# Reordering VectorE, ScalarE and the loads at the two transitions of a fast-matrix-product feed-forward block

**Trace summary.** How to read it: one execution, slowest core, us unless ns; L and a number is a source line. 1 busy time by engine, 2 the same in 40 slices (tenths; PEclk the granted TensorE clock), 3 DMA queues, 4 the chain that set the end, 5 groups by cost and what they waited for, 6 DMA issues and landing times. The chain is left out here.

```text
span 2528.3 us, 35724 instructions
## 1 busy us (share of the span) xinstructions
PE 2433.0 (96%) x13107; PEld 1931.4 (76%) x13107; DVE 1499.7 (59%) x2193; ACT 1051.6 (42%) x2024; POOL 1050.0 (42%) x818
## 2 busy tenths in 40 slices
PE   7999899999999999999999998899999999999998
PEld 6788456878888887887788877764787888888787
DVE  3231653585554567883563235568258888888777
ACT  3200663453333334464233244368255444444444
POOL 4343127165554542331455553253434454453321
PEclk9999999999999999999999999999999999999999
DMA  4110113213323359871111200000411332337975
GB/s 138 46 49 21 51 34 134 100 42 109 116 90 103 120 190 332 284 264 51 51 47 50 55 18 2 3 17 1 166 67 59 115 111 88 111 111 253 326 262 216
DMA packets 165489, 278.30 MB, mean 110 GB/s; under 512 B 16597, under 2 KB 64960, under 8 KB 165320
## 3 DMA queue, kind: packets, MB, share of 16 engines
q1 hardware_dynamic: 160384, 259.15, 30.6%
q10 hardware_dynamic: 4936, 16.90, 1.7%
HBM read 218.81 MB, written 57.18 MB: 109 GB/s over the span
## 5 line engine op out<-in xcount | busy, mean ns | idle before, releaser
L1334 POOL TENSOR_TENSOR ring_lo_conv<-operand_sum_conv,ring_hi_conv 128x512 fp32r<-128x512 f32 x140 | 199.3, 1436 | 269.6 <-ACT ring_hi_conv L1585 269.6
L1334 POOL TENSOR_TENSOR ring_lo<-operand_sum,ring_hi 128x512 fp32r<-128x512 f32 x140 | 189.4, 1364 | 251.5 <-ACT ring_hi L1585 251.5
L115 POOL TENSOR_TENSOR w_hi<-w_raw,zero 128x512 fp32r<-128x512 f32 x92 | 106.9, 1162 | 273.7 <-PE bank L178 199.6
L178 PE MATMUL bank<-xt_hi,w_hi 128*128 128x512 f32 x384 | 149.5, 389 | 0.0
L178 PE MATMUL bank<-xt_lo,w_hi 128*128 128x512 f32 x384 | 149.4, 389 | 0.0
L178 PE MATMUL bank<-xt_hi,w_lo 128*128 128x512 f32 x384 | 149.4, 389 | 0.0
L1458 PE MATMUL bank<-xt_hi,ring_hi_conv 128*128 128x512 f32 x352 | 138.1, 392 | 5.0 <-DVE hidden_raw_conv L1910 4.2
L1458 PE MATMUL bank<-xt_hi,ring_hi 128*128 128x512 f32 x352 | 138.3, 393 | 4.4 <-DVE hidden_raw L1910 3.4
L1459 PE MATMUL bank<-xt_lo,ring_hi_conv 128*128 128x512 f32 x352 | 137.7, 391 | 0.0
L1460 PE MATMUL bank<-xt_hi,ring_lo_conv 128*128 128x512 f32 x352 | 137.7, 391 | 0.0
L1459 PE MATMUL bank<-xt_lo,ring_hi 128*128 128x512 f32 x352 | 137.5, 391 | 0.0
(11 more groups left out here) (601 smaller groups left out, 6798.7 us busy)
## 6 DMA issues: line engine op xcount, KB each, us to landing
down_in<-in_w_down_dram SPq DMA_DIRECT2D x130, 256.0 KB, 4.6
down_in_conv<-in_w_ffn_down_dram SPq DMA_DIRECT2D x130, 256.0 KB, 4.5
up_raw<-in_w_gate_up_dram SPq DMA_DIRECT2D x88, 256.0 KB, 3.6
up_raw_conv<-in_w_ffn_up_dram SPq DMA_DIRECT2D x88, 256.0 KB, 3.6
down_in<-hidden_between SPq DMA_DIRECT2D x76, 256.0 KB, 3.9
down_in_conv<-hidden_between_conv SPq DMA_DIRECT2D x76, 256.0 KB, 3.7
w_raw<-in_w_mix_in_dram SPq DMA_DIRECT2D x64, 256.0 KB, 2.7
hidden_between<-hidden_sums SPq DMA_DIRECT2D x11, 1024.0 KB, 4.3
```

The source lines that it names most:

```text
L115: pool.tensor_tensor(m.w_hi[:, u, :], m.w_raw[:, u, :], zeros, ALU.add).then_inc(m.hi_done, 1)
L178: mm = pe.matmul(m.psum[b][:, :], lhs, rhs, start=k == 0 and i == 0, stop=k == KD - 1 and i == 2)
L1334: pool.tensor_tensor(shaped(ring_lo[SLOT[e]][:, :], e), source(e), shaped(ring_hi[SLOT[e]][:, :].bitcast(F32), e), ALU.subtract).then_inc( ...
```

**Timings so far.**

| what | before |
|---|---|
| time, median of 3 runs (lowest to highest) | 2530.96 us (2529.97 to 2534.45) |
| profiled execution: its own time, its span | 2529.97 us, 2528.3 us |
| granted TensorE clock, mean | 0.995 |
| TensorE matmuls busy | 2433.0 us, 96% |
| VectorE busy | 1499.7 us, 59% |
| ScalarE busy | 1051.6 us, 42% |
| GpSimd busy | 1050.0 us, 42% |

**Computes.**

```python
# first block, D_FF = 2816
x = x + merged @ w_out[l]
xn = rms_norm(x, ffn_norm_g[l])
gate, up = jnp.split(xn @ w_gate_up[l], 2, axis=-1)
x = x + (jax.nn.silu(gate) * up) @ w_down[l]
# second block
h = rmsnorm(x, w_norm_ffn[l])
u = causal_dwconv(h @ w_ffn_up[l], w_ffn_conv[l])
gate, val = jnp.split(u, 2, axis=-1)
x = x + (jax.nn.silu(gate) * val) @ w_ffn_down[l]
```

**Change tried.** Four things move, in both blocks unless `conv` says otherwise; the work itself stays the same. (1) `DEFER` goes from 8 to 5, so group 0 ends at unit 15 instead of 18, and the store of the last whole hidden pieces stands right ahead of the load of that unit. (2) At the start of the up product VectorE makes operand sum 9 inside the loop over the quarters of x (after k = 2) and leaves the corner of step 1 until the D1 differences and low parts are done; ScalarE makes the high part of step 9 earlier. (3) In the second block, the last quad's centre taps and taps run two in one iteration, and the gate products and the hidden sums follow sooner. (4) The additions of groups 0 to 4 to `acc` start sooner and run in consecutive iterations.

```diff
--- before.py
+++ after.py
@@ -936,7 +936,7 @@
            7: ((0, 0, ALU.add),), 6: ((1, 1, ALU.subtract),)}
 CHAINED = (7, 6)
 UNITS = [(gi, x, p) for gi, x in enumerate(DOWN) for p in range(FI)]
-DEFER = 8
+DEFER = 5
 UNITS.insert(FI - 1 + DEFER, UNITS.pop(FI - 1))
 LOADS = 6
 LOAD_AT = ((152, 154, 156), (80, 84, 88), (92, 64, 68), (72, 76, 66), (70, 74, 78), (82, 86, 90))
@@ -1285,11 +1285,11 @@
             for u in range(LOADS, N):
                 if u == FI - 3 and conv:
                     store_sums(FI - 2)
-                if u == FI + (2 if conv else 0):
+                if UNITS[u] == (0, DOWN[0], FI - 1):
                     store_whole(FI - 1)
-                if u == FI + (7 if conv else 3):
+                load_unit(u)
+                if u == FI + (7 if conv else 5):
                     store_sums(FI - 1)
-                load_unit(u)
                 if u == 2 * FI + 3:
                     sp.dma_start(g[:, :], gain.rearrange("(a n) -> a n", a=1).to_broadcast([P, D])).then_inc(in_g.sem, 16)
                 if 8 <= u < 24 and u % 2 == 0:
@@ -1694,10 +1694,10 @@
             high(8)
             high_d3(2)
             high_d6_d7(2)
+            high(9)
             evict_b22(3)
             high_d3(3)
             high_d6_d7(3)
-            high(9)
             copy_corner(0)
             high(10)
             copy_corner(2)
@@ -1727,8 +1727,11 @@
                 if g_ + 4 < UP:
                     high(g_ + 4)
                 q, d = last_quad(g_)
-                if conv and q >= 0 and d < 4:
+                if conv and q >= 0 and q < L and d < 4:
                     centre(q, d)
+                if conv and q == L and d < 2:
+                    centre(q, 2 * d)
+                    centre(q, 2 * d + 1)
                 if q >= 0 and q % 2 == 0 and d == (3 if conv else 1):
                     silu(q, 1)
                 if q >= 0 and q % 2 == 0 and d == ((5 if q else 4) if conv else 2):
@@ -1884,6 +1887,21 @@
                 dve.tensor_tensor(m.xt_lo[:, k, T[1]], xt_lo_f[:, k, T[1]], m.xt_hi[:, k, T[1]].bitcast(F32),
                                   ALU.subtract).then_inc(x_lo.sem, 1)
 
+            for k in range(KQ):
+                second_half(k)
+                d3_low(k)
+                if k == 2:
+                    sum_of(9)
+            dve.memset(raw[:, :, 0:PAD], 0.0).then_inc(x_lo.sem, 1)
+            sum_of(10)
+            for k in range(KQ):
+                dve.tensor_tensor(xf[:, k, :], xf[:, k, :], b22[:, k, :], ALU.add).then_inc(x_dif.sem, 1)
+            for k in range(KQ):
+                ge(dve, x_hi, X_HIGH[k, "D1"])
+                dve.tensor_tensor(xf_r[:, k, :], xf[:, k, :], d1_hi[:, k, :].bitcast(F32), ALU.subtract).then_inc(x_lo.sem, 1)
+            sum_of(11)
+            ge(dve, x_lo, 17)
+
             def corner(q, i, j):
                 return raw[:, 2 * (q % 2) + i, PAD + j * HALF:PAD + (j + 1) * HALF]
 
@@ -1909,21 +1927,6 @@
                     ge(dve, cop, corner_number[q, "less"])
                     dve.tensor_tensor(corner(q, 0, 0), m.psum[b[1]][:, :], corner(q, 0, 0), ALU.subtract).then_inc(cop.sem, 1)
 
-            for k in range(KQ):
-                second_half(k)
-                d3_low(k)
-            dve.memset(raw[:, :, 0:PAD], 0.0).then_inc(x_lo.sem, 1)
-            sum_of(9)
-            sum_of(10)
-            add_corner(1)
-            for k in range(KQ):
-                dve.tensor_tensor(xf[:, k, :], xf[:, k, :], b22[:, k, :], ALU.add).then_inc(x_dif.sem, 1)
-            for k in range(KQ):
-                ge(dve, x_hi, X_HIGH[k, "D1"])
-                dve.tensor_tensor(xf_r[:, k, :], xf[:, k, :], d1_hi[:, k, :].bitcast(F32), ALU.subtract).then_inc(x_lo.sem, 1)
-            sum_of(11)
-            ge(dve, x_lo, 17)
-
             def taps(q, n):
                 r, h = PIECES[n]
                 i, c, first = q // 2, 2 * (q % 2) + r, PAD + h * HALF
@@ -2002,6 +2005,7 @@
                 dve.scalar_tensor_tensor(m.xt_lo[:, k, T[h]], m.psum[n % 4][:, :], m.cols[:, next_gcol + k:next_gcol + k + 1],
                                          m.xt_hi[:, k, T[h]].bitcast(F32), ALU.mult, ALU.subtract).then_inc(t_lo.sem, 1)
 
+            add_corner(1)
             add_corner(3)
             for g_ in range(7, UP + N):
                 u = g_ - UP
@@ -2018,30 +2022,32 @@
                 if -2 <= u < N - 2:
                     low(u + 2)
                 q, d = last_quad(g_)
-                if conv and q >= 0 and 1 <= d < 5:
+                if conv and 0 <= q < L and 1 <= d < 5:
                     taps(q, d - 1)
-                if q % 2 and q >= 0 and d == ((5 if q > 1 else 3) if conv else 1):
+                if conv and q == L and 1 <= d < 3:
+                    taps(q, 2 * d - 2)
+                    taps(q, 2 * d - 1)
+                if q % 2 and q >= 0 and d == ((5 if 1 < q < L else 3) if conv else 1):
                     times(q, 1)
-                if q % 2 and q >= 0 and d == ((6 if q > 1 else 4) if conv else 2):
+                if q % 2 and q >= 0 and d == ((6 if 1 < q < L else 4 if q == 1 else 3) if conv else 2):
                     times(q, 0)
                 if conv and q % 2 == 0 and q >= 2 and 4 <= d < 7:
                     sum_hidden(q // 2 - 1, d - 4)
-                if conv and q == L and 8 <= d < 11:
-                    sum_hidden(FI - 1, d - 8)
+                if conv and q == L and 4 <= d < 7:
+                    sum_hidden(FI - 1, d - 4)
                 first_ = 2 if q == 1 else 3
                 if not conv and q % 2 and q >= 0 and first_ <= d < first_ + 3:
                     sum_hidden(q // 2, d - first_)
                 for t in range(4):
-                    if u == (19, 20, 21, 21)[t]:
+                    if u == (17, 18, 20, 21)[t]:
                         add_tile(0, t)
                 for gi in range(1, 6):
-                    if gi < 5:
-                        for t in range(4):
-                            if u == end_of(gi) + (2 if gi == 1 else 1) + 2 * t:
-                                add_tile(gi, t)
-                    elif end_of(gi) + 1 <= u < end_of(gi) + 3:
-                        add_tile(gi, 2 * (u - end_of(gi) - 1))
-                        add_tile(gi, 2 * (u - end_of(gi) - 1) + 1)
+                    if end_of(gi) + 1 <= u < end_of(gi) + (5 if gi < 5 else 3):
+                        if gi < 5:
+                            add_tile(gi, u - end_of(gi) - 1)
+                        else:
+                            add_tile(gi, 2 * (u - end_of(gi) - 1))
+                            add_tile(gi, 2 * (u - end_of(gi) - 1) + 1)
                 if g_ in (E + 3, E + 4):
                     if g_ == E + 3:
                         ge(dve, in_g, 16)
```

**Outcome.** Run time went up by 0.61%.

The changed kernel takes 2547.72 us (median of 5 runs, 2543.24 to 2556.15) against 2533.52 us for the kernel before on the same chip (5 runs, 2529.97 to 2537.87): the ratio is 1.0061, with a 95% interval of 1.0038 to 1.0086. It is slower by 14 us. The profiled execution took 2551.26 us, its span is 2549.5 us, and its mean granted clock is 0.991 against 0.995.

What follows compares the result with a forecast made beforehand. TensorE, busy 96% of the span, sets the end; only its waits are recoverable. Gains of 3.4, 3.8 and 3 us, about 10 us, less 1 to 3 us for crowding, net about 8 us: 2523.5 us, range 2516 to 2532.

Steps and rivals of the forecast that it cites:

- The step on the corner of the up product: Start of the up products: step 1's corner behind the D1 sums brings quad 0's corner 1.7 us forward, 3.4 us over two blocks.
- The step on the start of group 2: Down products: with group 0 ending three units sooner, the 1.50 and 2.29 us waits for its accumulation go, 3.8 us.
- the blocked queue as the way to the other side: Deferred unit's load waits for the store ahead; later loads slip 4 us per block, time near 2536 us; slower overall 0.13.
- The price of the crowded last quad: Second block's last quad: taps in two VectorE iterations, products and sums at once; low parts late by 1 to 3 us.
- The clock term: After each TensorE wait, matmuls step by 0.43 us, returning to 0.23 us some 4 us after restart; 3 us back.

**Why the prediction was wrong.**

**The outcome and its main causes.** The change was forecast to bring 2523.5 us, 7.5 us less than the 2531.0 us known for the kernel before, and took 2547.7 us against 2533.5 us. The 14.2 us come in the main from two of its moves, both in the down products. With the store of the last hidden piece put back two to four loads earlier in the load queue, the changed kernel took 2540.6 us, 7.1 us less. With the gate products and hidden sums of the last quad put back into later iterations, it took 2541.2 us, 6.5 us less. Each of these two differences is uncertain by nearly 5 us. The two were not put back together in the changed kernel, so that they add up to nearly the whole is not shown; but the kernel before with the shorter deferral and the earlier additions alone, without either of them and without the new head, took 2533.3 us against 2533.7 us, a ratio of 1.0003 (0.9987 to 1.0019).

**The step on the corner of the up product failed.** The prediction took the 3.45 us wait for quad 0's last corner as the end of a backlog of VectorE, and said that moving the corner of step 1 behind other work would shorten it by 1.7 us in each block. It looked at who waited for the corner that was held back in the kernel before, and not at who needs the one that is now held back. Step 9 of the up product needs the corner of step 1, and TensorE now waited 3.54 us there: VectorE finished that corner at 538.48 us, TensorE went on at 538.58. Also ScalarE, which works in order, waited 2.69 us for operand sum 9 before it copied the fourth quarter of x, and TensorE waited 2.15 us for that. The kernel before with this part of the change alone took 2535.3 us against 2534.3 us (ratio 1.0005, 0.9993 to 1.0017) instead of 3.4 us less; with the corner alone put back into the changed kernel the 3.54 us wait went, and waits of 2.50 us in block 1 and 3.45 us in block 2 for the old corner came back.

**The step on the start of group 2 failed.** Group 0 ends three units sooner, and for that reason the waits of 1.50 and 2.29 us for its additions were to go, 3.8 us in all. In the changed kernel they were 1.86 and 1.92 us. The load queue is in order, and the load of the deferred unit reads back what the store right ahead of it writes, so the queue stood still for 8.0 us in block 1 and 6.2 us in block 2. VectorE then waited 10.66 us for a load in block 1 and was late with the low part of a unit (2.71 us for TensorE) and with the additions. With the store earlier, the waits of 2.71, 1.86 and 1.92 us were all gone. Besides, the additions do not come sooner of themselves when the group ends sooner: of group 0's four the change leaves the last in iteration 21 of the loop, and that is the one that TensorE waited for. In block 1 its two operations,

```profile
1000.22 1.27 DVE L1989 TENSOR_TENSOR acc<-acc,bank 128x512 f32<-128x512 f32 x2
```

ended at 1001.49 us and TensorE went on at 1001.55 us. With the queue free that iteration was soon enough in block 1; with only the deferral and the earlier additions put into the kernel before, 1.55 us of wait for the same addition were left in block 2.

**The prediction named the blocked queue as the way to the other side, but made it too small and left it out of its sum.** It gave the queue 4 us in each block and the whole case 2536 us, inside a 13% chance of slower. In block 1 of the changed kernel the slower of the two stores took 7.9 us to land, and the load behind it was issued 0.1 us after that. Before the change the same two stores took 4.8 us (median of the two), ahead of unit 11, with their read-back seven units later, and the queue did not stand still for them. Why they took longer to land in the new place is open.

**The price of the crowded last quad was mis-sized.** The prediction allowed 1 to 3 us for VectorE's crowding by the paired taps and by the gate products and hidden sums that follow at once; the early gate products and hidden sums alone measured 6.5 us. What it had left out is GpSimd. In the trace of the changed kernel VectorE issued operations with two SBUF inputs without a gap up to 2345.57 us, and a GpSimd low part, whose median is 1.3 us, took 9.81 us beside them and ended 1.1 us after the last; TensorE waited 4.15 us for it, and the granted clock of the next window of 5 us was 0.75. The Trainium skill, page "SBUF — State Buffer", section "Who interferes with whom", says that a VectorE instruction with two SBUF inputs contends with a GpSimd instruction that reads SBUF, while one with at most one SBUF input, outside VectorE's two-port modes, does not. This case's traces agree: earlier in the changed kernel, from 2328.07 to 2331.45 us, beside the taps, which read one operand from PSUM, two of GpSimd's low parts took 1.30 and 1.29 us. When VectorE was made to wait once for GpSimd in the middle of that string, the operation took 3.90 us, ending 1.16 us after VectorE stopped. The time stayed at 2548.2 us; VectorE then came late itself (2.11 us for TensorE), and the second down product took 220.6 us against 223.5 us in the two profiled executions. So the shut-out is shown as a mechanism, but how the 6.5 us divide between it and VectorE's plain load stays open.

**The clock term did not come.** The prediction hoped for 3 us back from shorter stretches at the lower clock. The waits grew instead: the 4.15 us wait was followed by seven matmuls at a step of about 0.43 us instead of 0.23 us. The mean granted clock fell from 0.995 to 0.991 in the profiled executions, but that fall says little: it was 0.990 to 0.995 in 41 further runs of the kernel before, and a part of it lies in stages that the change does not touch.

**What was right.** TensorE is the bound and only waits can be gained or lost. In the down product of block 2, for example, its waits grew by 4.8 us (4.5 to 9.3), and the missing part of the granted clock, summed over windows of 5 us, grew by 1.7 us (1.7 to 3.4), which is 6.5 of the 7.2 us. The wait at the start of group 2 does answer to the shorter deferral once the queue is free, in block 1: with the store put back into the changed kernel, block 1 had no wait there and no other in its place, and its down product took 212.4 us against 214.3 us before. In block 2, with the deferral and the earlier additions alone, it went from 2.29 to 1.55 us only. Measured over the whole kernel the deferral is worth nothing that shows (from 3 us less to 5 us more), instead of the 3.8 us that were forecast.

**What to carry to other kernels.**

When work is moved behind other work on an in-order engine or queue, list who waits for the work that is now later, not only who waited for what is now earlier; the wait tends to move rather than go. A store and the load that reads it back should stand as many issues apart as the store takes to land, since a blocked queue holds back every load behind it. When a group of work ends sooner, look in which iteration the last piece of work behind it runs; the wait can stay as long as that one stays. A dense string of VectorE operations with two SBUF inputs can be paid for twice: in VectorE's own lateness and by GpSimd, which may be shut out until the string ends.

**What the runs showed of the hardware that was not expected.**

GpSimd was shut out not for one VectorE instruction but for a whole string of them: 9.81 us beside thirteen instructions of 0.68 to 1.21 us each, ending 1.1 us after the last. The Trainium skill, page "SBUF — State Buffer", section "SBUF: two separate sides", says that whichever of the two starts first holds the shared ports for its whole instruction and the other fully blocks; here the runs add that VectorE's next instruction took its turn again and again ahead of the waiting GpSimd one. It does not come every time. In block 1 of the kernel before and of the kernel in which only the head of the up product was changed, the down products have the same program, and the same GpSimd operation took 2.09 us in one execution and 8.69 us in the other, with a wait of 2.00 us of TensorE behind it. In the first, VectorE's next operation took 1.78 us instead of 0.68 us: there GpSimd got its turn after one VectorE instruction. Of the eight profiled executions of this case five show the long operation at that place, 8.68 or 8.69 us, and three the short one of 2.07 to 2.09 us; what decides between them is open. A single trace of such a kernel can therefore show or hide 2 us.
